# The last stage of a two-branch attention layer: three bank pairs, six early x buffers, one normalisation moved, the last tile in halves

**Profiler page.** One profiled execution on the slowest core, in us unless ns is written; L12 is line 12 of the kernel. 1 busy time (PEld: TensorE's weight loads), 2 busy tenths in 40 slices (PEclk: granted clock), 3 DMA queues, 4 the chain that ended last, 5 costly groups with the idle time before them and its releaser, 6 DMA issues.

```text
span 577.0 us, 10591 instructions; the slowest of 8 cores (569.5 to 577.0 us)
## 1 busy us (share of the span) xinstructions
PE 478.9 (83%) x3014; PEld 191.6 (33%) x3014; DVE 379.5 (66%) x716; ACT 416.9 (72%) x736; POOL 165.2 (29%) x118
## 2 busy tenths in 40 slices
PE   0146499789899999898999898999898988878994
PEld 0032165344333333333333333333333323233441
DVE  0444467773047767878777878776887776666765
ACT  1301666244599999999999999999999889932442
POOL 1510897456002123123213212312321332310000
PEclk9986889899899999999999999999999999998998
DMA  7899768524501221211411211231225546857885
GB/s 117 195 155 227 169 200 192 169 84 79 102 1 29 55 29 29 56 28 28 75 28 29 55 28 29 41 45 28 48 36 103 100 65 110 85 147 277 287 298 212
DMA packets 71579, 58.69 MB, mean 102 GB/s; under 512 B 55122, under 2 KB 61026, under 8 KB 70756
## 3 DMA queue, kind: packets, MB, share of 16 engines
q1 hardware_dynamic: 60772, 36.42, 25.1%
q0 software_dynamic: 10752, 21.60, 21.2%
HBM read 48.12 MB, written 10.50 MB: 102 GB/s over the span
## 4 chain that ended last, share of the span: by engine, by line
PE 39%; DMA 17%; ACT 14%; issue 13%; DVE 8%; POOL 6%; SPq 1%; POOLq 0%; ACTq 0%; DVEq 0%
PE psum L673 9%; ACT big L829 9%; PE psum L725 8%; PE psum L625 6%; PE psum L639 5%; DMA big<-x 5%; DMA scr<-row 4%; DMA big<-w_ada 4%; PE psum L641 4%; DMA big<-big 4%; ACT big L843 3%; PE psum L607 2%; DVE big L1044 2%; DVE big L996 2%; PE psum L701 2%
## 5 line engine op out<-in xcount | busy, mean ns | idle before, releaser
L829 ACT ACTIVATE big<-psum 128x1024 bf16<-128x1024 f32 x256 | 248.2, 1027 | 12.1 <-PE psum L626 9.2
L473 POOL TENSOR_TENSOR big<-big 128x1536 bf16<-128x1536 f32 (+1 forms) x32 | 84.7, 2648 | 238.8 <-DVE big L1058 238.8
L1044 DVE CUSTOM_DVE_ANT_0 big<-psum,big 128x384 f32<-128x384 f32 (+1 forms) x128 | 75.2, 588 | 50.0 <-PE psum L701 48.5
L639 PE MATMUL psum<-big 128*64 128x512 bf16 x256 | 100.3, 392 | 4.9 <-DVE big L990 2.8
L625 PE MATMUL psum<-big 64*128 64x512 bf16 x256 | 84.3, 379 | 21.7 <-ACT big L829 20.8
L640 PE MATMUL psum<-big 128*64 128x512 bf16 x256 | 100.6, 393 | 0.0
L642 PE MATMUL psum<-big 128*64 128x512 bf16 x256 | 97.5, 381 | 0.0
L641 PE MATMUL psum<-big 128*64 128x512 bf16 x256 | 97.5, 381 | 0.0
L673 PE MATMUL psum<-big 128*128 128x512 bf16 x352 | 92.0, 384 | 0.0
L626 PE MATMUL psum<-big 64*128 64x512 bf16 x256 | 85.3, 383 | 0.0
L843 ACT ACTIVATE big<-big 128x384 f32<-128x384 f32 (+1 forms) x128 | 78.2, 611 | 6.4 <-DVE big L1044 6.0
(11 more groups left out here) (115 smaller groups left out, 671.3 us busy)
## 6 DMA issues: line engine op xcount, KB each, us to landing
big<-x SPq DMA_DIRECT2D x24, 512.0 KB, 5.9
out<-big SPq DMA_DIRECT2D x16, 512.0 KB, 3.3
big<-w_ada POOLq DMA_DIRECT2D x6, 1024.0 KB, 11.7
big<-x POOLq DMA_DIRECT2D x8, 512.0 KB, 9.7
big<-w_col POOLq DMA_DIRECT2D x13, 256.0 KB, 9.8
big<-big SPq DMA_DIRECT2D x80, 32.0 KB, 3.4
scr<-row POOLq DMA_DIRECT2D x1, 2048.0 KB, 24.5
big<-w_out POOLq DMA_DIRECT2D x8, 256.0 KB, 5.9
```

The source lines that it names most:

```text
L473: e.tensor_tensor(out=P4[hb][:, :, jsl], in0=s4[hb][:, :, jsl], in1=den[:, i0:i0 + 4].unsqueeze(2).broadcast_to([128, 4, 128 * (c1 - c0)]) ...
L639: e.matmul(bank(OB1, lo), V[:, kb, 0:64], pt[:, 0, :], start=st, stop=sp_)
L829: e.activation(out=PT[i % 4], in_=psum[:, sL:sL + 2, :], func=AF.Exp, scale=0.125).then_inc(s_exp, 1)
L1044: e.tensor_tensor_reduce(out=s4[hb][:, h % 4, jsl], in0=bank(7)[:, 0:128 * (c1 - c0)], in1=BT[:, h, jsl], scale=-0.125, scalar=nsink[:, h: ...
```

**Starting point.**

- time, median of 3 runs: 581.2 us (578.59 to 596.19)
- time of the profiled execution: 578.55 us
- span of the profiled execution's slowest core: 577.0 us
- spans of the 8 cores: 569.5 to 577.0 us
- busy, share of the span: TensorE, VectorE, ScalarE, GpSimd: 83%, 66%, 72%, 29%
- the last stage's output matmuls (line 725): 256, 387 ns mean, 58.4 us busy
- HBM read and written: 48.12 MB, 10.50 MB

**Reference program.**

```python
mod = c_act @ w_ada[l] + b_ada[l]
shift, scale, gate = jnp.split(mod, 3, axis=-1)
h = rms_norm(x, g_pre[l]) * (1.0 + scale[:, None, :]) + shift[:, None, :]
proj = h @ w_in[l]
qa, ka, va, ga, qb, kb, vb, gb = jnp.split(proj, split_idx, axis=-1)
...
oa = global_attention(qa, ka, va) * jax.nn.silu(ga)          # branch A, 8 heads of 64
...
ob = window_attention(qb, kb, vb, rel_table, sink_b[l]) * jax.nn.silu(gb)   # branch B
y = jnp.concatenate([oa, ob], axis=-1) @ w_out[l]            # 2048 x 1024 x 1024 for a core
x = x + gate[:, None, :] * rms_norm(y, g_post[l])
```

**Modification.**

- The products of the output go round three bank pairs (0 and 1, 2 and 3, 4 and 5). Tile 2 waits for the copies of A's last sums out of banks 4 and 5; from tile 3 on a tile waits for the scaling of the tile three before it.
- Six x buffers lie where `hT` was, the normalised input, as four pieces of 256 words each. The first four are loaded by SyncE after branch B's block 13, the next two after block 14, once the gate's projections that read this part of `hT` are done.
- A's last normalisation leaves the middle stage: one reciprocal follows each of the tiles 0 to 3, the two products follow tile 4.
- The last tile is scaled, added to x and stored in two halves.

```diff
--- before.py
+++ after.py
@@ -207,8 +207,10 @@
         PTB = [bf16v(o_B + 4608 + i * 1536, 1536).rearrange("p (b q) -> p b q", b=24) for i in range(2)]
 
 
+        NXR = 6
         ytile = [f32v(o_QKA + i * 1024, 1024) for i in range(3)]
-        xr = [f32v(o_QB + i * 1024, 1024) for i in range(3)]
+        hT_f = f32v(o_hT, 8192).rearrange("p (k w) -> p k w", k=8)
+        xr = [hT_f[:, 4 * (i % 2):4 * (i % 2) + 4, 256 * (i // 2):256 * (i // 2) + 256] for i in range(NXR)]
         junk5 = PT[0]
 
         def bank(b, parts=slice(0, 128)):
@@ -236,7 +238,7 @@
         d_wo = [sem(f"d_wo{i}") for i in range(8)]
         d_shuf = [sem(f"d_shuf{i}") for i in range(12)]
         d_ptb = [sem(f"d_ptb{i}") for i in range(2)]
-        d_xr = [sem(f"d_xr{i}") for i in range(3)]
+        d_xr = [sem(f"d_xr{i}") for i in range(NXR)]
         d_out = [sem(f"d_out{i}") for i in range(3)]
 
         s_init, s_cexp, s_cact, s_mod, s_a1 = sem("s_init"), sem("s_cexp"), sem("s_cact"), sem("s_mod"), sem("s_a1")
@@ -272,6 +274,9 @@
             return (0, 1) if i % 2 == 0 else (2, 3)
 
         OB1, OB2 = 4, 5
+
+        def out_bank(tb):
+            return (0, 2, 4)[tb % 3]
 
 
 
@@ -349,15 +354,27 @@
                 if n == 10:
                     e.wait_ge(s_fev, number[("ga", 2, 3)] + 1)
                     e.dma_start(out=grow, in_=bgate_d).then_inc(d_bgate, 16)
-            for tb in range(3):
-                e.dma_start(out=xr[tb], in_=x_v[tb]).then_inc(d_xr[tb], 16)
-            for tb in range(NT):
+                if n == 13:
+                    e.wait_ge(s_f, number[("ga", 3, 1)] + 1)
+                    for tb in range(4):
+                        sp_xr(e, tb)
+                if n == 14:
+                    e.wait_ge(s_f, number[("ga", 3, 2)] + 1)
+                    for tb in range(4, NXR):
+                        sp_xr(e, tb)
+            for tb in range(NT - 1):
                 e.wait_ge(s_yadd, tb + 1)
                 e.dma_start(out=out_v[tb], in_=ytile[tb % 3]).then_inc(d_out[tb % 3], 16)
-                if tb + 3 < NT:
-                    e.dma_start(out=xr[tb % 3], in_=x_v[tb + 3]).then_inc(d_xr[tb % 3], 16)
+                if tb + NXR < NT:
+                    sp_xr(e, tb + NXR)
+            for u in range(2):
+                e.wait_ge(s_yadd, NT + u)
+                e.dma_start(out=out_v[NT - 1][:, u * 512:(u + 1) * 512], in_=ytile[(NT - 1) % 3][:, u * 512:(u + 1) * 512]).then_inc(d_out[(NT - 1) % 3], 16)
             for i in range(3):
-                e.wait_ge(d_out[i], 16 * len(range(i, NT, 3)))
+                e.wait_ge(d_out[i], 16 * (len(range(i, NT, 3)) + (1 if i == (NT - 1) % 3 else 0)))
+
+        def sp_xr(e, tb):
+            e.dma_start(out=xr[tb % NXR], in_=x_v[tb].rearrange("p (k w) -> p k w", k=4)).then_inc(d_xr[tb % NXR], 16)
 
         def sp_shuffle(e, r, nt):
             tsl = slice(nt * 512, (nt + 1) * 512)
@@ -712,14 +729,16 @@
             mm.then_inc(s_bpv, 1)
 
         def pe_out(e, tb):
-            b0 = 0 if tb % 2 == 0 else 2
+            b0 = out_bank(tb)
             if tb % 4 == 0:
                 e.wait_ge(s_ap, 6 * (13 + tb // 4))
             e.wait_ge(s_bo, tb + 1)
             if tb < 2:
                 e.wait_ge(s_exp, nA - 1 + tb)
-            if tb >= 2:
-                e.wait_ge(s_yt, tb - 1)
+            if tb == 2:
+                e.wait_ge(s_apc, 2 * 16)
+            if tb >= 3:
+                e.wait_ge(s_yt, tb - 2)
             for n in range(2):
                 for ch in range(8):
                     mm = e.matmul(bank(b0 + n), GT[:, ch, tb * 128:(tb + 1) * 128], woslot[SLOT_WO[ch]][:, n * 512:(n + 1) * 512],
@@ -919,9 +938,9 @@
                         dve_gate_copy(e, a)
                     elif part == 1:
                         dve_feat(e, k, a, b)
-                if G >= 1 and k8 < 4:
+                if 1 <= G < 16 and k8 < 4:
                     dve_a_recip(e, G - 1, k8)
-                if G >= 1 and k8 == 4:
+                if 1 <= G < 16 and k8 == 4:
                     dve_a_post(e, G - 1)
                 for k, a, b, part in (work[m - 3] if 3 <= m < nM + 3 else ()):
                     if k in ("ga", "gb") and part == 1:
@@ -929,18 +948,35 @@
                 if m >= 2 and m - 2 < nM and (m - 2) % 4 == 3:
                     dve_b_den(e, (m - 2) // 8, ((m - 2) % 8) // 4)
             for tb in range(NT):
-                b0 = 0 if tb % 2 == 0 else 2
-                yi = tb % 3
-                e.wait_ge(s_yrstd, tb + 1)
-                if tb >= 3:
-                    e.wait_ge(d_out[yi], 16 * (tb // 3))
+                dve_y(e, tb)
+                if tb < 4:
+                    dve_a_recip(e, 15, tb)
+                if tb == 3:
+                    dve_b_out(e, NT - 1)
+                if tb == 4:
+                    dve_a_post(e, 15)
+
+        def dve_y(e, tb):
+            b0, yi, xi = out_bank(tb), tb % 3, tb % NXR
+            e.wait_ge(s_yrstd, tb + 1)
+            if tb >= 3:
+                e.wait_ge(d_out[yi], 16 * (tb // 3))
+            if tb < NT - 1:
                 e.scalar_tensor_tensor(out=ytile[yi].rearrange("p (u q) -> p u q", u=2), in0=psum[:, b0:b0 + 2, :], scalar=rstd5[:, tb:tb + 1],
                                        in1=GG.rearrange("p (u q) -> p u q", u=2), op0=ALU.mult, op1=ALU.mult).then_inc(s_yt, 1)
                 e.wait_ge(s_yt, tb + 1)
-                e.wait_ge(d_xr[yi], 16 * (tb // 3 + 1))
-                e.tensor_tensor(out=ytile[yi], in0=ytile[yi], in1=xr[yi], op=ALU.add).then_inc(s_yadd, 1)
-                if tb == 3:
-                    dve_b_out(e, NT - 1)
+                e.wait_ge(d_xr[xi], 16 * (tb // NXR + 1))
+                y4 = ytile[yi].rearrange("p (k w) -> p k w", k=4)
+                e.tensor_tensor(out=y4, in0=y4, in1=xr[xi], op=ALU.add).then_inc(s_yadd, 1)
+                return
+            e.wait_ge(d_xr[xi], 16 * (tb // NXR + 1))
+            for u in range(2):
+                usl = slice(u * 512, (u + 1) * 512)
+                e.scalar_tensor_tensor(out=ytile[yi][:, usl], in0=bank(b0 + u), scalar=rstd5[:, tb:tb + 1], in1=GG[:, usl],
+                                       op0=ALU.mult, op1=ALU.mult).then_inc(s_yt, 1)
+                e.wait_ge(s_yt, tb + 1 + u)
+                y2 = ytile[yi][:, usl].rearrange("p (k w) -> p k w", k=2)
+                e.tensor_tensor(out=y2, in0=y2, in1=xr[xi][:, 2 * u:2 * u + 2, :], op=ALU.add).then_inc(s_yadd, 1)
 
         def dve_hT(e, nt, fills):
             for f in fills:
```

**Outcome.** The kernel now needs 1.1% less time.

The changed kernel takes 573.74 us (median of 4 runs, 572.97 to 574.08), the kernel before 581.11 us. The ratio is 0.9886, with a 95% interval of 0.9852 to 0.9919, that is about 6.6 us less.

The account below looks back on a forecast made before the run. TensorE was taken to pace the last stage, at 3.54 us a tile; removing 1.17 + 2.52 + 1.76 = 5.45 us, about 6 us with small later gaps, gave 575 us from 581.2, range 571 to 580 us.

Parts of the forecast that it names:

- The sum of 5.45 us: Last stage's beginning: 1.17 + 2.52 + 1.76 us of TensorE's lost time, all expected to leave the path.
- the 2.52 us of waiting before tile 3: TensorE's wait, as VectorE stands 3.71 us for the first x; loading x before the stage should remove it.
- the 1.76 us of low clock behind it: After the pause before tile 3, 16 matmuls take 5.30 us in place of 3.54; expected to go.
- tile 2's 1.17 us: TensorE's wait before tile 2 for tile 0's bank pair; three pairs should give it a free one.
- the small later gaps: Later in the last stage; added without a size of their own to 5.45 us, making about 6 us.
- it costs nothing between the tiles: A's last reciprocals and products, moved behind the first output tiles, fit VectorE's slack there by their durations.
- The last tile in halves: Kernel's end: counted as zero; VectorE does the same work in four passes, only the last store gets smaller.
- The way to the slower side: x loads beside the transposes ahead of tile 0 might stretch them 8 us more, giving about 584 us.

**Why the prediction was right, and where its accounting was not.**

**The time and its size: right.** 575 us were forecast and 573.74 measured (ratio 0.9886, interval 0.9852 to 0.9919). The sum of 5.45 us, read as what TensorE lost at the stage's beginning on the slowest core, was close: that core's stage, from the start of the first output matmul to that of the last, was 62.5 us before and is 55.7 us on nearly every core after, 6.8 us less; 1.07 us of that lie in the later tiles, which leaves 5.7 us for the beginning. The stage's entry hardly moved by its median (504.9 and 504.65 us).

**The main cause: the third bank pair.** Put alone into the kernel before, it gives 573.4 us, ratio 0.9884 (0.9848 to 0.992), the gain of the whole change; the stage falls from 61.05 to 55.75 us by the cores' median, while VectorE still waits 3.88 us for the first x. The early x alone gives 576.7 us, ratio 0.993 (0.9905 to 0.9956), stage 58.1 us.

**The step that failed: how the loss was shared out.** The prediction put the 2.52 us of waiting before tile 3 and the 1.76 us of low clock behind it down to the x loads, which start earlier, and only tile 2's 1.17 us to the third pair. With the third pair alone all of it went, though x came as late as before. The wait for x was VectorE's. It became TensorE's only because tile 3 needed the pair that VectorE frees behind that wait; with three pairs it needs one that was free about 2 us earlier, and the next pair in question is free just as tile 4 begins (scaling ended at 523.41 us, tile 4 began at 523.56). With the early x alone tile 3's loss goes too, as the prediction had it (tiles 2 and 3 run in one piece of 7.07 us), but tile 2's 1.17 us and the later gaps stay. So two guards stand before the same loss, and either removes it; behind the third pair the early x has nothing left to give that the times show. A gain that two parts share cannot be put down to one of them from the releaser that a row names; that row says who came last, not whose removal is needed. The sum survived this, since it counted the loss once.

**Tile 2's 1.17 us: right that the third pair removes it; the reason it arose was not told.** Tile 0's pair came back late because its scaling waited for ScalarE, which loads a function table, 1.28 us, between the first tile's square and its reciprocal root. VectorE, busy with A's last normalisation, was ready only 0.39 us before, so the load and the normalisation lay side by side there. The load is still there in the changed kernel, and TensorE doesn't wait for it.

**The mis-sized term: "the small later gaps", some 0.5 us.** They were 1.07 us, and they too belong to the third pair: with the early x alone they stayed. Handing back a pair takes a square, two small operations and a scaling, as a rule 3.15 us from the square's start to the scaling's end. With the steps between the engines this makes 7.01 us for two tiles, where TensorE alone needs 6.90; two longer turns cost another 0.35 and 0.29 us. The Trainium skill has both sides of this, in "Perfetto Trace Analysis": under "Matmuls" that independent groups should go round different PSUM banks so that their evacuation overlaps the next group's matmuls, and under "Optimization Strategy" that a gap which repeats, on the engine that should be kept busy, can mean too little PSUM for the next tile. This trace agrees: the kernel went round two pairs, and the third took 1.07 us of repeated gaps away.

**A's last normalisation: right that it costs nothing between the tiles, and it cost nothing in its old place either.** With it put back, the kernel took 573.6 us (ratio 0.9895, 0.9855 to 0.9935) and the stage 55.7 us on seven of eight cores; the eighth, at 57.4 us, had a low clock after a wait for a transpose. Where the normalisation is gone, VectorE idles 5.07 us at that place, waiting for ScalarE's first result.

**The last tile in halves: counted as zero, about 0.25 us.** From the last matmul's start to the end of the span 8.15 us became 7.9 us by the cores' median. The last store of 256 KB lands in 2.0 us where one of 512 KB takes 3.2 us, and VectorE's four passes give 0.3 us of that back (3.0 us from the first to the end of the last, 2.7 us before). The halves were not run alone. But with the early x alone this end is 8.2 us, with the third pair alone 8.25 us, and with all but the moved normalisation 7.95 us, so the halves are the likely cause; the early x and the third pair together without them were not run.

**The way to the slower side: did not come.** The prediction's fear was that the x loads stretch the transposes ahead of the first tile by 8 us. The loads do run beside them, and the transposes issued from 478 to 500 us land later (medians of 9.6 to 10.7 us on the five cores looked at, 8.7 to 9.5 us before), but the product that waits for them ahead of the first tile waited at most 1.0 us on any core, against 1.1 us before. With the normalisation put back and the x loads as early, one core did wait 1.80 us there, its granted clock was 0.72 over the next 6 us and its stage 57.4 us; whether the x loads had a part in this wait is not shown.

**Why 6.6 us and not 5.6.** By the cores' median the stage gave 5.35 us and the end 0.25 us. The time is that of the slowest core; in the profiled execution of before the four cores that entered the stage last also lost most, 61.85 us on average against 60.15 us, and for them the gain is 6.4 us. This rests on one execution of each kernel, and by these two alone the slowest core's span fell 4.5 us, since after the change the slowest is a core that enters the stage late; so this part is argued, not shown.

**What to carry to other kernels.**

When a row says that TensorE waited for VectorE and VectorE for a DMA, count the bank sets before speeding up the DMA: another set lets the consumer's wait pass unseen, and it also takes away the small gaps of every later turn, which an earlier load doesn't touch. Compare the time in which a set comes round (from one tile's start in it to the next one's) with the time that TensorE alone needs for as many tiles as there are sets; at 7.01 against 6.90 us two sets were too few. Where two parts of a change guard against the same wait, count the gain once and run each part alone before saying which one made it.

**What the runs showed of the hardware that was not expected.**

A wait for x alone was not enough to bring the clock down. Before, VectorE waited for x on all cores (2.6 to 4.6 us), but only cores 2 and 7 show a granted clock of 0.83 over 520 to 530 us, with tile 3's interval at 7.82 and 7.43 us. TensorE had paused 2.52 and 2.14 us there; cores 0 and 5, with longer pauses of 2.92 and 3.37 us, stayed at 1.00. So the length of the pause by itself does not tell which core's clock falls. In the changed kernel two cores (1 and 7) show 0.66 and 0.83 over 460 to 470 us, after waits of 2.1 and 1.5 us for a transpose, while cores 2 and 4, after waits of 1.65 and 1.47 us for the same one, stayed at 1.00. Cores 1 and 7 entered the stage last, at 508.9 and 508.2 us. No early x load had been issued then. The median entry is 504.65 us, so these two were some 4 us late, as much as a part of this change is worth; the parts were therefore told apart by the stage's length and not by the time alone.
